# A hybrid attention block on eight cores: early parameter load, norm on finished scores, query splits ahead of the last head, turned weights ahead of exp and ln

**Profiler page.** How to read it: one execution, slowest core, us unless ns; L and a number is a source line. 1 busy time by engine, 2 the same in 40 slices (tenths; PEclk the granted TensorE clock), 3 DMA queues, 4 the chain that set the end, 5 groups by cost and what they waited for, 6 DMA issues and landing times.

```text
span 454.9 us, 6341 instructions; the slowest of 8 cores (444.3 to 454.9 us)
## 1 busy us (share of the span) xinstructions
PE 397.3 (87%) x2146; PEld 340.9 (75%) x2146; DVE 258.2 (57%) x377; ACT 233.7 (51%) x356; POOL 25.6 (6%) x19
## 2 busy tenths in 40 slices
PE   0799999948869999998689999999999999786982
PEld 0467878837768987897578998998999997664772
DVE  0898956975230660465646546441313467886984
ACT  1998757752040660456637527332225369556774
POOL 1030030000000001000100011021011000000000
PEclk9999999985585999999969999999999999999997
DMA  7993450460022785001200557354128599999501
GB/s 198 316 270 97 92 140 0 104 175 0 1 92 91 237 276 184 0 1 48 93 0 6 179 234 282 101 232 138 47 93 324 169 307 336 308 281 320 175 0 48
DMA packets 35945, 68.19 MB, mean 150 GB/s; under 512 B 2425, under 2 KB 15353, under 8 KB 35914
## 3 DMA queue, kind: packets, MB, share of 16 engines
q1 hardware_dynamic: 35194, 67.46, 46.8%
q10 hardware_dynamic: 720, 0.34, 0.3%
HBM read 67.27 MB, written 0.52 MB: 149 GB/s over the span
## 4 chain that ended last, share of the span: by engine, by line
PE 67%; ACT 11%; DVE 10%; issue 7%; DMA 3%; ACTq 1%; DVEq 0%; SPq 0%
PE psT L930 12%; PE psC L664 7%; PE psT L941 7%; PE psB L687 6%; PE psB L742 5%; DVE LOW L594 4%; PE psA L742 4%; ACT HIGH L1048 4%; PE psA L900 3%; PE psB L951 3%; PE psC L862 3%; PE psA L962 3%; PE psT L723 2%; DMA ple_gain<-in_gains 2%; PE psT L785 2%
## 5 line engine op out<-in xcount | busy, mean ns | idle before, releaser
L594 DVE TENSOR_TENSOR LOW<-RAW,HIGH 128x1024 fp32r<-128x1024 f32 x74 | 87.5, 1218 | 23.7 <-ACT HIGH L1048 23.7
L1048 ACT ACTIVATE HIGH<-RAW 128x1024 fp32r<-128x1024 f32 x74 | 74.5, 1055 | 10.0 <-DMA RAW<-in_w_in 6.0
L930 PE MATMUL psT<-WT,hnh 128*128 128x512 f32 (+1 forms) x192 | 50.0, 347 | 0.0
L930 PEld LDWEIGHTS psT<-WT,hnh 128*128 128x128 f32 x192 | 34.0, 188 | 4.5
L1428 DVE TENSOR_TENSOR ahl<-psT,ahh 128x512 fp32r<-128x512 f32 x8 | 5.5, 692 | 50.0 <-ACT ahh L1048 50.0
L930 PE MATMUL psT<-WT,hnl 128*128 128x512 f32 (+1 forms) x96 | 33.3, 347 | 0.0
L628 POOL TENSOR_TENSOR hnf<-hnf,small 128x1024 f32<-128x1024 f32 x8 | 16.4, 2046 | 269.8 <-DMA hnf<-in_x 269.8
L900 PE MATMUL psA<-HT,QP 128*128 128x512 f32 (+1 forms) x144 | 30.1, 364 | 0.9 <-DVE QP L1428 0.9
L664 PE MATMUL psC<-HIGH,hTo 128*128 128x512 f32 x96 | 29.7, 409 | 0.5 <-DVE LOW L594 0.5
L900 PEld LDWEIGHTS psA<-HT,QP 128*128 128x128 f32 x144 | 24.6, 196 | 5.1 <-issue 1.3
L900 PE MATMUL psB<-HT,QP 128*128 128x384 f32 (+2 forms) x144 | 25.5, 330 | 0.0
(11 more groups left out here) (226 smaller groups left out, 913.6 us busy)
## 6 DMA issues: line engine op xcount, KB each, us to landing
RAW<-in_w_in SPq DMA_DIRECT2D x64, 512.0 KB, 6.0
xt<-in_x_t SPq DMA_DIRECT2D x8, 512.0 KB, 12.0
RAW<-in_wk_t SPq DMA_DIRECT2D x8, 512.0 KB, 4.3
hnf<-in_x SPq DMA_DIRECT2D x8, 512.0 KB, 4.3
RAW<-in_w_out_sb SPq DMA_DIRECT2D x8, 512.0 KB, 7.7
RAW<-in_w_out_gla SPq DMA_DIRECT2D x8, 512.0 KB, 7.4
RAW<-in_w_out SPq DMA_DIRECT2D x8, 512.0 KB, 6.6
RAW<-in_w_ple_gate SPq DMA_DIRECT2D x8, 512.0 KB, 6.3
```

The lines of the kernel that those rows point to most:

```text
L594: ins_of(LOW[raw_slot[n]][:, :], raw(n)[:, :], HIGH[high_slot[n]][:, :].bitcast(F32), ALU.subtract).then_inc(w_low, 1)
L930: mm = t.matmul(at((name, k))[:, (g - 4 * half) * P:BANK], h_, WT[:, g:4 * half + 4, j, b, :], start=j == 0 and (a, b) == PASSES[0], stop= ...
L1048: return s.activation(out_, in_, ACT.Copy, scale=scale)
```

**Old kernel.**

- median of 3 runs: 458.63 us (456.63 to 460.13)
- the profiled execution, its own time: 456.5 us
- span of its slowest core (core 1): 454.9 us
- spans of all cores: 444.3 to 454.9 us
- PE busy: 397.3 us (87%)
- VectorE, ScalarE busy: 258.2 us (57%), 233.7 us (51%)
- DMA: 68.19 MB, mean 150 GB/s

**Task.**

```python
h = rmsnorm(x, g_mix)
z = h @ w_in                      # q_a k_a v_a lr_a gate_a q_b k_b v_b gate_b m_a m_b
log_a = log_sigmoid(lr_a @ w_alpha + b_alpha) / 16
o_a = gla_mixer(q_a, k_a, v_a, log_a)          # 4 heads, chunks of 64, decays exp(cumsum(log_a))
y_a = (rmsnorm(o_a, g_gla_out) * silu(gate_a)) @ w_out_gla
o_b = stick_breaking(q_b, k_b, v_b)            # 8 heads, strictly causal
y_b = (o_b * silu(gate_b)) @ w_out_sb
x = x + (sigmoid(m_a) * y_a + sigmoid(m_b) * y_b) @ w_out
x = x + sigmoid(rmsnorm(x, g_ple) @ w_ple_gate) * (p @ w_ple)
out = rmsnorm(x, g_final)
```

**Patch.** It has four parts.

1. **Start.** The two gains and the low-rank weights come in one load, `front_in` (128x144), first on ScalarE's queue; the gate weights `walp_raw` follow there and leave SP's queue. VectorE copies the gains out of it (`gains_kept`), and ScalarE waits for that. SP loads xt1 before ka0. The split of ka0 comes behind xt1's parts, and PE does the low-rank products of xt1 before the key products of xt0 and xt1.
2. **Norm.** `scale_keys` goes. Keys of heads 0 and 1 are copied by ScalarE (`take_keys`); for heads 2 and 3 the two products with decays read PSUM, and the second frees it. The norm comes on the finished scores instead: `take_off` scales by `small`, and one VectorE operation on 128x8x64 multiplies the scores on the diagonal at the end. On ScalarE the copy of `qaT` now stands ahead of the gate logs of head 1.
3. **Query splits.** The high parts of qb3 to qb6 stand before the decays of head 3, the low part of qb3 before its sums, those of qb4 and qb5 before its products. `take_queries(0)` and `(1)` stand before `take_off` of head 2.
4. **Turned weights.** In stage 5 the exp that gives the weights of the group before, the high parts of turned weights (ScalarE), and their low parts, the low part of the gate piece and of the x slice (VectorE) stand ahead of exp and ln, and of scan and subtraction.

```diff
@@ scores and memory
-    gain = place("gain", [P, KD], R3 + 24.53125)
-    ple_gain = place("ple_gain", [P, KD], R3 + 24.5625)
+    gains = place("gains", [P, 2 * KD], R3 + 24.53125)
+    gain, ple_gain = gains[:, 0:KD], gains[:, KD:2 * KD]
+    front_raw = place("front_raw", [P, 2 * KD + KD * RANK], R1 + 54)
@@ SyncE
                 sy.dma_start(xt[k][:, :], x_t[k * P:(k + 1) * P, :]).then_inc(x_in[k], 16)
-                if k == 0:
+                if k == 1:
                     load(0)
...
-            sy.dma_start(walp_raw[:, :], alpha).then_inc(alpha_in, 16)
@@ TensorE
-                if k == 0:
+                if k == 1:
                     is_split(piece_of["ka", 0])
-                for half in range(2):
-                    mm = key_products(0, half, k)
+                for i in ((), (0, 1), (2,), (3,), (4,), (5,), (6,), (7,))[k]:
+                    for half in range(2):
+                        mm = key_products(0, half, i)
@@ ScalarE
-            act.dma_start(gain[:, :], gains[:, 0:KD]).then_inc(gains_in, 16)
-            act.dma_start(wlr_raw[:, :, :].rearrange("p k r -> p (k r)"), w_lr).then_inc(wlr_in, 16)
-            act.dma_start(ple_gain[:, :], gains[:, KD:2 * KD]).then_inc(gains_in, 16)
+            act.dma_start(front_raw[:, :], front_in).then_inc(front_params_in, 16)
+            act.dma_start(walp_raw[:, :], alpha).then_inc(alpha_in, 16)
...
-            act.wait_ge(gains_in, 32)
+            act.wait_ge(gains_kept, 1)
...
+            def take_keys(h):
+                is_full(act, ("k", h))
+                frees(copy(ke128[h][:, :], at(("k", h))[:, :]), ("k", h))
...
                     ins = copy(dst[:, :, h * OWN:(h + 1) * OWN],
-                               at(("off", h))[:, c0:c0 + OWN * n].rearrange("p (g t) -> p g t", t=OWN))
+                               at(("off", h))[:, c0:c0 + OWN * n].rearrange("p (g t) -> p g t", t=OWN),
+                               small[:, RS + j:RS + j + 1])
...
             high_parts("qb", 2)
+            high_parts("qb", 3)
             gate_logs(3)
+            high_parts("qb", 4)
             take_off(1)
-            high_parts("qb", 3)
+            high_parts("qb", 6)
             decays(3)
...
+            take_queries(0)
+            high_parts("qb", KD - 1)
+            high_parts("ga", 0)
+            take_queries(1)
             take_off(GH - 2)
...
+                if 1 <= i <= NB:
+                    g = GROUPS[i - 1]
+                    is_taken(act, ("z", g))
+                    s.activation(T2[g][:, 0:(g + 1) * P], T2[g][:, 0:(g + 1) * P], ACT.Exp).then_inc(z_w, 1)
+
+                if i >= 2:
+                    g = GROUPS[i - 2]
+                    for r, (j0, n) in enumerate(w_rounds(g)):
+                        high_turn(("w", g, r), WT[:, g, j0:j0 + n, HI, :])
+                if i < NB:
                     act.wait_ge(z_abs, i + 1)
                     s.activation(a, a, ACT.Exp, scale=-1.0).then_inc(z_exp, 1)
                     act.wait_ge(z_exp, i + 1)
                     s.activation(a, a, ACT.Ln, bias=1.0).then_inc(z_ln, 1)
@@ VectorE
-            dve.wait_ge(gains_in, 32)
+            dve.wait_ge(front_params_in, 16)
+            v.tensor_copy(gains[:, :], front_raw[:, 0:2 * KD]).then_inc(gains_kept, 1)
+            dve.wait_ge(gains_kept, 1)
...
-            def scale_keys(h):
-
-                is_full(dve, ("k", h))
-                frees(v.tensor_tensor(ke128[h % 2][:, :], at(("k", h))[:, :], norm[:, :], ALU.mult), ("k", h))
...
+            diag = AT[:, :].rearrange("p (j x) -> p j x", x=NB * GW + GW)[:, :, 0:GW]
+            v.tensor_tensor(diag, diag, small[:, RS:RS + NB].rearrange("p (j o) -> p j o", o=1).to_broadcast(
+                [P, NB, GW]), ALU.mult).then_inc(diag_part, 1)
```

More of the change, by code:

```diff
@@ L243, in hybrid_block @@
     ssum = place("ssum", [P, T], R1 + 48)
-    wlr_raw = place("wlr_raw", [P, KD, RANK], R1 + 52)
     wlr = place("wlr", [P, KD, 2, RANK], R1 + 52.5, F32R)
@@ L479, in hybrid_block @@
         GATE_STEPS = ("e0", "e1", "enb", "eb", "own_d", "own_i")
-        GLA_STEPS = ("cum", "dec", "step", "span", "kd", "ki", "qd", "qi", "qlate", "ke128",
+        GLA_STEPS = ("cum", "dec", "step", "span", "kd", "qd", "qi", "qlate", "ke128",
                      "near_0", "near_1", "far_0", "far_1")
@@ L1285, in _ @@
                     s.activation(a, a, ACT.Ln, bias=1.0).then_inc(z_ln, 1)
[L1286 to L1289 removed]
+                if i == NB - 1:
+                    high_scores(0, NB // 4)
                 if i == NB:
                     high_scores(NB // 4, NB // 2)
[L1293 to L1298 removed]
                 if i == NB:
@@ L1455, in _ @@
             x_low_part(0)
-            low_pieces("ka", 0)
             for k in range(1, KD):
                 x_low_part(k)
+                if k == 1:
+                    low_pieces("ka", 0)
                 if k >= 2:
@@ L1524, in gla_head @@
                                            ALU.add))
-                if h:
+                if 1 <= h < GH - 1:
                     low_pieces("qb", h - 1)
-                is_taken(dve, ("k", h))
                 dve.wait_ge(gate_done, gate_at(h, "eb"))
-                k_ = ke128[i][:, :]
-                done_(v.tensor_tensor(enb[i][:, :], k_, enb[i][:, :], ALU.mult))
-                done_(v.tensor_tensor(eb[i][:, :], k_, eb[i][:, :], ALU.mult))
-                if h == 0:
-                    scale_keys(1)
+                if h < 2:
+                    is_taken(dve, ("k", h))
+                    k_ = ke128[i][:, :]
+                else:
+                    is_full(dve, ("k", h))
+                    k_ = at(("k", h))[:, :]
+                done_(v.tensor_tensor(enb[i][:, :], k_, enb[i][:, :], ALU.mult))
+                ins = v.tensor_tensor(eb[i][:, :], k_, eb[i][:, :], ALU.mult)
+                if h >= 2:
+                    frees(ins, ("k", h))
+                if h == GH - 1:
+                    low_pieces("qb", 6)
                 dve.wait_ge(gate_done, gate_at(h, "own_i"))
@@ L1548, in gla_head @@
                 if h == GH - 1:
-                    low_pieces("qb", 3)
-                wait("ki")
+                    low_pieces("qb", KD - 1)
+                wait("kd")
                 done_(v.tensor_tensor(ke128[i][:, :].rearrange("p (c t) -> p c t", t=CHUNK), enb[i][:, :].rearrange(
@@ L1584, in _ @@
                 sums(h)
+                if h == GH - 1:
+                    low_pieces("qb", 5)
                 gla_head(h)
@@ L1623, in _ @@
                     v.tensor_tensor(z, z, norm[:, 0:w], ALU.mult).then_inc(z_norm, 1)
-                    dve.wait_ge(z_relu, i + 1)
-                    dve.wait_ge(z_ln, i + 1)
-                    v.tensor_tensor_scan(y[:, ::-1], a[:, ::-1], y[:, ::-1], 0.0, ALU.add, ALU.add).then_inc(cum, 1)
-                    dve.wait_ge(cum, i + 1)
-                    frees(v.tensor_tensor(y, z, y, ALU.subtract), ("z", g))
                 if i >= 2:
@@ L1638, in _ @@
                     low_slice(0)
+                if i < NB:
+                    dve.wait_ge(z_relu, i + 1)
+                    dve.wait_ge(z_ln, i + 1)
+                    v.tensor_tensor_scan(y[:, ::-1], a[:, ::-1], y[:, ::-1], 0.0, ALU.add, ALU.add).then_inc(cum, 1)
+                    dve.wait_ge(cum, i + 1)
+                    frees(v.tensor_tensor(y, z, y, ALU.subtract), ("z", g))
                 if i == NB - 1:
@@ L1792 @@
     shared = {
-        "x": rows(x[0]), "x_t": rows(x[0].T), "gains": np.concatenate([by_partition(g_mix[0]), by_partition(g_ple[0])], 1),
-        "w_in": rows(w_in[0]), "w_lr": by_partition(w_in[0][:, lr:lr + rank]), "wk_t": rows(w_in[0][:, kb:kb + d].T),
+        "x": rows(x[0]), "x_t": rows(x[0].T), "w_in": rows(w_in[0]),
+        "front_in": np.concatenate([by_partition(a) for a in (g_mix[0], g_ple[0], w_in[0][:, lr:lr + rank])], 1),
+        "wk_t": rows(w_in[0][:, kb:kb + d].T),
         "alpha": alpha_rows(w_alpha[0], b_alpha[0]), "g_gla_out": rows(g_gla_out[0]),
@@ L1798 @@
     }
-    order = ["consts", "x", "x_own", "p_own", "x_t", "x_own_t"] + [n for n in shared if n not in ("x", "x_t")]
+    order = ["consts", "x", "x_own", "p_own", "x_t", "x_own_t", "front_in"] + [
+        n for n in shared if n not in ("x", "x_t", "front_in")]
     maps = []
```

51 lines of the change are left out of this document (20 added, 31 removed).

**Outcome.** The kernel now needs 3.9% less time.

The changed kernel took 440.9 us (median of 4 runs, 438.73 to 441.27) beside 458.71 for the kernel before in the same job: a ratio of 0.9605, with a 95% interval of 0.9557 to 0.9654. The forecast was 433 in a range of 425 to 447. The direction and the range held; of the 25.6 us forecast, 17.8 came.

The account below looks back on a forecast made before the run. It took PE's 8.3 us wait for qb3 and the half clock behind it as the main cost: 454.9 - 2.5 (start) - 26 (middle) + 3 (score stage) + 1.6 + 2.1 gave 433 us, range 425 to 447.

Parts of the forecast that it names:

- middle, from qa0: Stretch up to the first key-query product: 26 us less, bounds 5 to 28.9.
- score stage: From first score product to first weighting of rows: 3 us later, bounds -3 to +9, old waits replaced by new ones.
- part 2: Prediction's section on the norm and the query splits together, the middle of the kernel: 26 us less.
- 3.2 us of waits remain, none over 1.5: Middle: PE's waits left before the first key-query product, in place of 8.3 us and later ones.
- My own sign of being wrong: Clock row at 0.5 anywhere between 96 and 130 us for over 5 us, or score stage ending over 9 us later.
- rival (a): Middle: clock falls all the same, last 12 us of that work at double time, 445 us; chance 0.17.
- full-clock sum: Middle: 23.0 us of PE work at full clock plus 3.2 of waits, 26.2 instead of 51.9 us.
- term of 4.1 us: Middle: 4.52 us of PE work at clock 0.93, counted as 4.1 at full clock, within the 23.0.
- likeliest case's own range: Whole kernel, forecast case without the rivals: 426 to 439 us; chance of that case 0.56.
- rival (b): Score stage: new waits of nearly 3 us drop the clock, PE becomes the bound, +9 not +3, 439 us; chance 0.14.
- My reading of GpSimd's price: Start: POOL's gate-weight split slows VectorE by 1.2 us, hidden behind PE's key products; the skill's lock would cost up to 2.1.
- my sign for them: Score stage: scans begin 6 to 7 us after the norm's multiplication.

**Why the forecast held, and where it missed.**

| Step | forecast | measured |
|---|---|---|
| ScalarE's first activation | at 8.4 | at 6.00 |
| copy of the gains; key products | 0.2; at 13.8 | 0.17; at 13.86 |
| start, at qa0 | -2.5 | -2.6; alone -2.9 (-1.1 to -4.7) |
| norm on the scores | about 0 | 1.0003 alone |
| qb3 in time; idle time of PE left | yes; 3.2 us | yes; 2.5 us (93 to 125.8) |
| clock of 96 to 120 | near 1 | 1.00 on one core, half in places on seven |
| middle, from qa0 (97.1 before) | -26, so 71.1 us | -19.6, so 77.5 us, on the slowest; 70.4 us on core 0 |
| scan behind the norm's multiplication | 6 to 7 us | 7.6, 9.1, 8.2 and 7.5 us in the first four groups |
| PE's third to sixth group late by | 1.6, 4.5, 5.4, 7.0 | its four waits add up to 1.6, 4.1, 5.2, 8.4 |
| score stage | +3 | +3.3 median, +2.2 on the slowest |
| key-query stage, rest | 0 | +0.9, +1.3 |

The step that failed is in part 2: "3.2 us of waits remain, none over 1.5", from which I took the clock as full. The waits were of that size (1.40 and 1.07 the longest). But they, or what PE does around them, were enough for the clock to fall on seven cores of eight, which cost these 1.5 to 7.1 us against core 0, and the metric is the slowest core. My own sign of being wrong came: a clock of 0.5 between 96 and 130 us for over 5 us, on core 2:

```profile
114.00:127.00 13.00, 13.00 (x49) 11.67 (x49) 1.89 (x5) 2.40 (x9) 0.00 (x0) 0.50 0.32 95
```

That is rival (a) in a milder form: it asked for 12 us more, and core 2 paid 7.1. My price for it (445) was too high and my chance for it (0.17) too low; the truth lies between the two cases. Core 0 shows that the full-clock sum (71 us from qa0) was right, but for its term of 4.1 us, which should read 4.2 (4.52 x 0.93). The time of 440.9 is 8 above the forecast, and 6.4 of that is this step (26 less 19.6). It lies outside the likeliest case's own range (426 to 439) and inside the stated one only because that reached over the rivals. That it is close to the 439 of rival (b) is chance: (b) wanted 9 us in the score stage.

The profile of before could have told me. I read both stretches of half clock there as the price of the one wait of 8.32 us. But core 1 was back at 1.00 from 126 to 132 us and fell again behind two waits of under 2 us, as the argument for rival (a) touches on. Stretches, then PE's timeline between them:

```profile
126.00:132.00 6.00, 2.52 (x16) 2.02 (x15) 1.72 (x2) 4.25 (x13) 0.00 (x0) 1.00 0.45 161
133.00:146.00 13.00, 13.00 (x50) 11.80 (x49) 2.04 (x4) 0.13 (x1) 0.00 (x0) 0.50 0.16 49
```

```profile
129.50 0.63 PE L648 MATMUL psT<-cst,qnb 128*128 128x128 f32 x4 [1.85 <-ACT qnb L1048]
131.76 0.47 PE L862 MATMUL psC<-HIGH,hTo 128*128 128x512 f32 x1 [1.63 <-DVE LOW L594]
```

At the start one step was off and it did not matter: ScalarE began 2.4 us earlier than forecast, and the key products came when ka0's landing allowed them, as in the forecast. My reading of GpSimd's price, a loss smaller than the whole operation, left out when the two overlap. In the earlier trace rows GpSimd still had 1.23 us to go when VectorE's additions began (29.51 + 2.08 - 30.36), and VectorE lost 1.21; in the changed kernel 0.97 us were left (7.95 + 2.06 - 9.04), and it lost 0.77. In the first case the loss is all but the whole rest of GpSimd's operation, in the second most of it.

The score stage went by the mechanism I gave, in sign and place and, in the profile, nearly in size: the scan behind the low part, waits for the subtraction in place of those for WT. The scans came later than my sign for them asked. And I had let the low clock of that stage (0.66 in 225 to 235) go with its waits, and it came back behind the new ones (core 2 has 0.91 in 172 to 190 and 0.93 in 190 to 215). By ratio part 4 costs some 5 us where I charged 3.

On the Trainium skill ("TensorE: Matmul & The Clock Gate", section "Part 1: The HAM clock gate (the "warmup" mystery)"), whose 13/16 I left out of the sum: the two profiles of before and after bear that out (1.00 at 36.00 of 36.00 and 33.00 of 33.00 us busy), and the other chips' do not, as the last section shows.

**What to carry to other kernels.**

When one long wait is removed, ask what clock the stretch with the remaining short waits will have, on the slowest of the cores and not on a typical one; price that case between full clock and the clock of before. Read which operations stand on the chain of a loop and which only stand beside it: a transfer of work into an engine's gap (VectorE between multiplication and scan) gave 1.7% (0.9332 / 0.9491), while putting it ahead of the scan with ScalarE's turned weights ahead of exp and ln (part 4) cost 1.2%. And work taken off an engine that waits anyway (the scalings, 1.0003) is worth nothing.
